# The down-projection weights of each expert move from SyncE's DMA queue to one of GpSimd's

**Trace summary.** How to read it: one execution, slowest core, us unless ns; L and a number is a source line. 1 busy time by engine, 2 the same in 40 slices (tenths; PEclk the granted TensorE clock), 3 DMA queues, 4 the chain that set the end, 5 groups by cost and what they waited for, 6 DMA issues and landing times.

```text
span 1431.4 us, 16984 instructions
## 1 busy us (share of the span) xinstructions
PE 1335.6 (93%) x6800; PEld 704.3 (49%) x6800; DVE 431.3 (30%) x1009; ACT 179.4 (13%) x411; POOL 13.3 (1%) x13
## 2 busy tenths in 40 slices
PE   6999999899999999999999898898988989889897
PEld 3568888699978444334433243232332323324332
DVE  3422453683335232222221222122221222122122
ACT  0002333414310100000000000000000000000000
POOL 0100000000000000000000000000000000000000
PEclk9998999999999999999999999999999999999999
DMA  7442232130027898899999999999999999999997
GB/s 306 161 169 83 73 114 109 60 118 1 1 98 292 342 391 360 367 427 429 426 429 427 426 430 426 427 429 426 427 429 426 427 429 426 427 429 426 428 428 301
DMA packets 33632, 456.35 MB, mean 319 GB/s; under 512 B 4126, under 2 KB 4510, under 8 KB 6078
## 3 DMA queue, kind: packets, MB, share of 16 engines
q1 hardware_dynamic: 33598, 455.87, 76.5%
HBM read 454.80 MB, written 1.05 MB: 318 GB/s over the span
## 4 chain that ended last, share of the span: by engine, by line
PE 71%; DMA 25%; DVE 2%; issue 1%; SPq 1%; ACT 0%; POOL 0%; DVEq 0%; POOLq 0%
PE banks L1302 67%; DMA arena<-experts 24%; PE banks L1305 4%; DVE arena L1013 1%; SPq L477 0%; DMA arena<-x 0%; DVE arena L728 0%; DVE arena L817 0%; ACT arena L1156 0%; DVE arena L605 0%; ACT arena L1167 0%; DVE arena L819 0%; ACT arena L1192 0%; ACT arena L1194 0%; ACT arena L1187 0%
## 5 line engine op out<-in xcount | busy, mean ns | idle before, releaser
L1302 PE MATMUL banks<-arena 128*64 128x512 f32 (+11 forms) x6152 | 1260.1, 479 | 77.4 <-DMA arena<-experts 57.4
L1302 PEld LDWEIGHTS banks<-arena 128*64 128x64 f32 (+4 forms) x6152 | 636.1, 161 | 637.6 <-issue 596.0
L1084 DVE COPY arena<-banks 128x512 f32<-128x512 f32 x32 | 22.1, 692 | 353.4 <-PE banks L1302 353.4
L1050 DVE TENSOR_TENSOR arena<-banks,arena 128x512 f32<-128x512 f32 x64 | 44.1, 689 | 232.2 <-PE banks L1305 232.2
L1305 PEld LDWEIGHTS banks<-arena 128*128 128x128 f32 (+3 forms) x648 | 70.5, 140 | 84.5 <-issue 81.1
L1305 PE MATMUL banks<-arena 128*128 128x128 f32 (+3 forms) x648 | 97.0, 280 | 14.1 <-DVE arena L618 10.6
L1279 ACT ACTIVATE arena<-arena 128x256 f32<-128x256 f32 x64 | 26.7, 416 | 575.4 <-DVE arena L1054 575.4
L1277 ACT COPY arena<-banks 128x512 f32<-128x512 f32 x64 | 37.5, 585 | 273.0 <-PE banks L1302 273.0
L1013 DVE TENSOR_TENSOR arena<-banks,arena 128x512 f32<-128x512 f32 x32 | 22.1, 692 | 96.1 <-PE banks L1302 96.1
L1058 DVE SCALAR_TENSOR_TENSOR arena<-arena 128x256 f32<-128x256 f32 x64 | 27.3, 426 | 18.0 <-ACT arena L1279 18.0
L1156 ACT ACTIVATE arena<-arena 128x256 f32<-128x256 f32 (+2 forms) x56 | 22.9, 412 | 40.8 <-DVE arena L750 40.8
(11 more groups left out here) (168 smaller groups left out, 291.8 us busy)
## 6 DMA issues: line engine op xcount, KB each, us to landing
arena<-experts SPq DMA_DIRECT2D x192, 2048.0 KB, 28.4
arena<-weights SPq DMA_DIRECT2D x22, 2048.0 KB, 7.8
arena<-const SPq DMA_DIRECT2D x1, 1166.5 KB, 11.9
arena<-x SPq DMA_DIRECT2D x2, 512.0 KB, 4.3
arena<-mem SPq DMA_DIRECT2D x1, 1024.0 KB, 14.0
arena<-x SPq DMA_DIRECT2D x1, 1024.0 KB, 17.5
out<-arena SPq DMA_DIRECT2D x2, 512.0 KB, 2.9
arena<-up SPq DMA_DIRECT2D x2, 256.0 KB, 17.5
```

Of the source, the lines that this page charges most:

```text
L1050: eng.tensor_tensor(hb.rearrange("p (g c n) -> p g c n", g=2, c=4), psum[:, 6, :].rearrange("p (c g n) -> p g c n", g=2, c=4), bc(bias, 3, ...
L1084: eng.tensor_copy(osb, psum[:, 7, :]).then_inc(s["bank7_out"], 1)
L1302: return pe.matmul(o, lhsT, rhs, start=start, stop=stop, skip_group_check=True)
```

**Starting point.**

| what | value |
|---|---|
| median of 3 runs | 1434.61 us (1431.42 to 1436.38) |
| profiled execution, its own time | 1433.21 us |
| its span in the trace | 1431.4 us |
| TensorE busy | 1335.6 us, 93% |
| VectorE busy | 431.3 us, 30% |
| ScalarE busy | 179.4 us, 13% |
| GpSimd busy | 13.3 us, 1%, 13 instructions |
| DMA | 456.35 MB, mean 319 GB/s, nearly all on queue q1 |
| fetches of expert weights | 192 of 2048 KB, all by SyncE, median 28.4 us from issue to landing |
| TensorE waiting for expert weights | 57.4 us |

**Computes.**

```python
def moe_ffn(h, router_w, router_b, w1, b1, w2, b2):
    ...
    for e in range(N_EXPERTS):            # 32
        hid = t @ w1[e] + b1[e]           # w1[e]: 1024 x 2048, 8 MiB
        x_glu = jnp.minimum(hid[:, ::2], SWIGLU_LIMIT)
        x_lin = jnp.clip(hid[:, 1::2], -SWIGLU_LIMIT, SWIGLU_LIMIT)
        act = x_glu * jax.nn.sigmoid(SWIGLU_ALPHA * x_glu) * (x_lin + 1.0)
        out = out + gate[:, e:e + 1] * (act @ w2[e] + b2[e])   # w2[e]: 1024 x 1024, 4 MiB
```

**Change tried.** SyncE issues the up units alone, in the order of experts, each as soon as its slot has been read. GpSimd, after its small operations of the mixer part, issues the down units, each when the down product of the expert before has read the slot. The slots, the sizes, the semaphores and TensorE's order stay. One early GpSimd operation pair (inverse square roots of two token tiles) now stands between its first two fetches. The loops for further rounds, not run on this input's one round, change likewise.

```diff
 # SyncE
-            def reload(k, E, e, j):
-                ago = 2 if j in TWICE else 1
-                if j == W2_AT:
-                    sp.wait_ge(s["o_half"], E + 1)
-                elif j == W2_AT + 1:
-                    sp.wait_ge(s["o_full"], E + 1)
-                else:
-                    sp.wait_ge(s["h_full" if j % 2 else "up_half"], (E - ago) * 2 + (j // 2 + 1))
-                load(k, e, j)
-            def reload_expert(k, E, e, before):
-                for j in (0, 1):
-                    reload(k, E, e, j)
-                for j in (W2_AT, W2_AT + 1):
-                    reload(1 - k, E - 1, before, j)
-                for j in (2, 3):
-                    reload(k, E, e, j)
+            def reload(k, E, e):
+                for j in range(W2_AT):
+                    sp.wait_ge(s["h_full" if j % 2 else "up_half"], (E - 2) * 2 + (j // 2 + 1))
+                    load(k, e, j)
...
             load(1, 1, 1)
-            sp.wait_ge(s["first_half"], 1)
-            load(0, 0, W2_AT)
             filled(sp, ("out", 1, 1))
-            load(0, 0, W2_AT + 1)
             load(1, 1, 2)
             filled(sp, ("logits", 1))
             load(1, 1, 3)
...
-            with sp.Fori(2, NE // 2) as i:
+            with sp.Fori(1, NE // 2) as i:
                 for k in range(2):
-                    reload_expert(k, i * 2 + k, i * 2 + k, i * 2 + (k - 1))
+                    reload(k, i * 2 + k, i * 2 + k)
 # GpSimd
+            def load(k, e, j):
+                eng.dma_start(unit_slots[j][k], ins["experts"][bass.ds(e, 1), j].rearrange("e p n -> (e p) n")
+                              ).then_inc(expert_in[j][k], 16)
+            def reload(k, E, e):
+                eng.wait_ge(s["o_half"], E + 1)
+                load(k, e, W2_AT)
+                eng.wait_ge(s["o_full"], E + 1)
+                load(k, e, W2_AT + 1)
+            eng.wait_ge(s["first_half"], 1)
+            load(0, 0, W2_AT)
             for t in range(TT):
                 b, used = BANK[("out", t, 1)]
                 inv_sqrt(bank_free[b], used + 1, rstd[:, 4 + t:5 + t], stat[:, 6 + t:7 + t], 1, s["x1_r"])
+            filled(eng, ("out", 1, 1))
+            load(0, 0, W2_AT + 1)
+            reload(1, 1, 1)
+            with eng.Fori(1, NE // 2) as i:
+                for k in range(2):
+                    reload(k, i * 2 + k, i * 2 + k)
```

More of the change, by code:

```diff
@@ L553, in _ @@
                 with sp.Fori(1, rounds) as r:
-                    reload_expert(0, r * NE, 0, NE - 1)
-                    reload_expert(1, r * NE + 1, 1, 0)
-                    with sp.Fori(1, NE // 2) as i:
+                    with sp.Fori(0, NE // 2) as i:
                         for k in range(2):
-                            reload_expert(k, r * NE + i * 2 + k, i * 2 + k, i * 2 + (k - 1))
-            for j in (W2_AT, W2_AT + 1):
-                reload(1, rounds * NE - 1, NE - 1, j)
+                            reload(k, r * NE + (i * 2 + k), i * 2 + k)
             for t in range(TT):
@@ L586, in _ @@
                 inv_sqrt(bank_free[b], used + 1, rstd[:, 4 + t:5 + t], stat[:, 6 + t:7 + t], 1, s["x1_r"])
+            filled(eng, ("out", 1, 1))
[4 more added lines that the diff above has]
+                    reload(k, i * 2 + k, i * 2 + k)
+            rounds = load_rounds(eng)
+            with eng.If(rounds > 1):
+                with eng.Fori(1, rounds) as r:
+                    with eng.Fori(0, NE // 2) as i:
+                        for k in range(2):
+                            reload(k, r * NE + (i * 2 + k), i * 2 + k)
         @block.vector
```

**Forecast.** The prediction took the experts to be bound by the transfer of their weights, with DMA engines full at 427 GB/s from 600 to 1400 us. It summed 1434.6 - 7.3 + 4 + 2 = 1433 us, range 1425 to 1452 us.

**After the run.** Change in run time: -0.54%.

The kernel now takes 1426.34 us (median of 6 runs, 1421.96 to 1429.78) against 1434.21 us of the kernel before in runs on the same chips: 7.9 us less, a ratio of 0.9946 with a 95% interval of 0.9927 to 0.9965. The profiled execution has a span of 1424.3 us, 7.1 us shorter than before. The forecast was 1433 us, in a range of 1425 to 1452 us; the time is inside it, 1.3 us above its lower end. A gain of over 0.3% came, which had the smallest of the three chances (0.27, against 0.35 for no change and 0.38 for a loss).

The account below looks back on a forecast made before the run.

Parts of the forecast that it names:

- In the saturated stretch a second queue brings nothing sooner: From 600 to 1400 us, DMA engines full at 427 GB/s: a second queue only shares the rate differently; waits for weights stay.
- The idle time behind the held units closes: Two gaps, one before the burst from 592.49 us: 4 x (0.62 + 0.17 + 0.68 + 0.35) = 7.3 us; last byte up to that much sooner.
- The end gives back 4 us: After up unit 1 of expert 31 lands: kernel's end 17 us behind the last byte, against 13 us before.
- The forecast's 17 us: At the kernel's end: estimated time from the last byte to the end, against 13 us before the change.
- Two interleaved queues cost 2 us: A third of the bytes leave the queue running at 427 GB/s; an estimated 2 us, with no row pricing it.
- The strongest way to the other side: Two queues or GpSimd's descriptors run 1.5% below 427 GB/s over some 940 us: 14 us, ending at 1446; slower side 0.38.

**Why the change won 8 us, and where the prediction missed.**

The main cause: in the fixed order of one queue, the fetch of a down unit waited for its only slot, and up units with free slots stood behind it. Around 530 to 600 us, while TensorE and not the transfers set the pace, the DMA engines ran dry for it. Taking the up units out of that line moved 10.4 us of transfers up (403 to 426 GB/s over 30 us, 332 to 426 over 40 us). From 600 us on the engines are full at 427 GB/s, so what is won before reaches the last byte: it came 10.6 us sooner (1418.7 to 1408.1 us). Of that 3.5 us were given back behind it, and the span shrank by 7.1 us, the median by 7.9 us.

That it is the order and not the second queue is shown from both sides. With GpSimd's queue kept but SyncE made to wait as before, the idle time came back (331 GB/s from 560 to 600 us) and the kernel took 1438.7 us against 1435.07. With one queue alone, but the fetches in the order in which slots come free for the first experts and the old order from expert 20 on, it took 1425.1 us, a ratio of 0.9942 where the change has 0.9946.

The steps of the prediction:

- In the saturated stretch a second queue brings nothing sooner. Right: 427 GB/s from 600 to 1400 us before and after. The Trainium skill, "DMA: Bandwidth & Descriptors", section "Issuing engines are not separate DMA queues", says that fetches from several engines run on the same 16 DMA engines and interleave, and that starting them from several saves only the issuing time. The trace agrees on the rate. On the saving the kernel with one queue and a better order shows something else to look at: what counted was not the time of an issue (0.33 us on SyncE, 0.53 us on GpSimd) but the waits ahead of it.
- The idle time behind the held units closes. Right in its mechanism; the term was sized too small, 7.3 us where 10.4 were won. I counted the DMA share of four stretches of 4 us. The share overstated the work where fetches set in again: from 568 to 572 us it read 0.83, but the rate was 258 GB/s, 60% of 427, and from 592 to 596 us 0.65 at 197 GB/s, 46%. By bytes the same four stretches lack 9.0 us. And I left out the stretch before 560 us, which ran at 403 GB/s and lacked 1.6 us.
- The end gives back 4 us, because TensorE still has 36 us of work when up unit 1 of expert 31 lands and four units are to come. Right, 3.5 us measured: the end stands 36 us behind that landing and 16.2 us behind the last byte, against 12.7 us before. The forecast's 17 us were a slip, as its own 36 - 19.7 make 16.3.
- Two interleaved queues cost 2 us. This step failed: the rate was 427 GB/s with two queues, and 428 in the kernel with two queues and the old waits. No row had stood for this cost, and no run shows it; it should not have been in the sum.
- The strongest way to the other side, a rate 1.5% lower at 1446 us (its own terms, 1434.6 - 7.3 + 4 + 14, make 1445), did not come, for the same reason.

The two errors, 3.1 us of gap too few and 2 us of cost too many, add up to 5 us, and turned a forecast of about 1428 us into one of 1433 us and "no change", with the smallest chance (0.27) on the side that came. That 1426.34 us lies within the range at all, 1.3 us above its lower end, owes something to luck: one of the six runs, at 1421.96 us, lies outside.

The second queue does have an effect of its own, on who is served first: a down unit lands some 14 us after its issue (14.5 us in the change, 14.2 us with the old waits kept), ahead of up units that were issued long before it. That is what the end seems to pay for, argued from when the units landed and not from a run of its own. Up unit 1 of expert 31 was issued at 1332.1 us and landed 56.2 us later, while the first down unit of expert 30, issued at 1368.5 us, landed at 1382.6 us; from the landing of that up unit TensorE worked 36 us to the end. In the kernel before, the same up unit was there 27.7 us ahead of the last byte (at 1391.0 us), in the change 19.8 us. The end stands 16.2 us behind the last byte in both kernels with two queues, and 12.7 and 12.8 us in the two kernels with one queue that end in the old order.

But one queue can end worse. With one queue and the order of release kept to the very end the kernel took 1436.77 us, no gain at all, although the gaps before 600 us were closed and the last byte landed at 1414.2 us, 4.5 us sooner than before. There down units stood behind up units fetched far ahead of their use. TensorE's last wait for weights ended at 1377.9 us, but it was late by then and had 53.5 us of work left; the DMA engines, with nothing left that might be fetched, stood idle for 9.5 us, which was a sign of the loss and not its cause. So the order in the queue matters even while the queue never runs dry: from 600 to 1380 us that kernel moved 428 GB/s.

**What to carry to other kernels.**

Where one engine issues all fetches in a fixed order, compare that order with the order in which the slots come free: a fetch that waits for a single-buffered slot holds up every free fetch behind it, and this costs exactly where the DMA share dips while SyncE waits, not where it reads 1.01. A second queue cures it, but so does another order on the same queue, and the order may have to change back near the end. Full DMA engines are not enough: count whether the bytes that they carry are those that TensorE needs next. Size such a gap in bytes (GB/s of the stretch against the full rate), over the whole stretch in which transfers are not full, and follow it to the last byte, to TensorE's last wait for weights, and then to the end.

**What the hardware showed that I had not expected.**

Fetches issued by GpSimd ran at the full rate beside those of SyncE: 2 MiB units on q0 (software_dynamic) and q1 (hardware_dynamic) together moved 427 GB/s, as q1 did alone. GpSimd was busy 0.53 us for each.

TensorE's waits for weights became fewer but longer (24 of up to 3.7 us and 41.2 us in all, where there had been 58 of up to 1.3 us and 57.4 us in all), and after some of them its granted clock fell. After a wait of 3.57 us that ended at 1301.92 us (columns as above: the third figure from the right is the granted clock):

```profile
1300.00:1304.00 4.00, 2.08 (x6) 0.77 (x8) 0.00 (x0) 0.00 (x0) 0.00 (x0) 0.66 0.99 422
1304.00:1308.00 4.00, 4.00 (x18) 1.22 (x16) 0.00 (x0) 0.59 (x1) 0.00 (x0) 0.91 1.03 438
1308.00:1312.00 4.00, 4.00 (x22) 1.31 (x20) 0.00 (x0) 0.00 (x0) 0.53 (x1) 1.00 1.00 426
```

Part of this time ran at 1.2 GHz, the lower of the two levels, and the 64 matmuls that followed took 15.34 us; after waits of 3.36 and 3.14 us the clock stayed up and the same 64 took 13.96 us. From 600 to 1400 us the mean clock was 0.98, where it had been 1.00, and over the whole span TensorE's busy time rose from 1335.6 to 1344.9 us for the same 6800 matmuls. TensorE soon waited for weights again (0.48 us from 1327.7 us on), so the transfers set the pace and I count this as no loss here; what it would cost in a kernel without that slack, no run shows.
